# Two mixture routers that read the raw residual: row factor and shift applied to the logits

## The chip, the cores and the metric

One core of a Trainium2 chip runs the whole program. The metric is device time in microseconds (us) of one execution. TensorE (PE, with its weight loads PEld), VectorE (DVE), ScalarE (ACT), GpSimd (POOL) and the DMA-issuing SyncE queue (SP) run side by side and wait for each other by semaphores.

## What is computed

Two transformer blocks over 256 tokens of 1024 channels, in fp32. The first has differential attention, the second a sparse attention and an RWKV branch. Each ends in a mixture of experts (16 and 32 experts, top 2 within the best group), whose input is the residual normed by row, scaled and shifted by channel. The router's logits are a product of that input:

```python
h = modulate(rmsnorm(x, norm_ffn), sh2, sc2)   # x * r(row) * norm * (1 + sc2) + sh2
g_logits = t @ w_rg + b_rg                     # 4 groups
e_logits = einsum('td,dge->tge', t, w_re) + b_re
g_idx = argmax(g_logits); top_v, top_i = top_k(e_logits[g_idx], 2)
```

With `x` the raw residual, `r` the factor of a row, `a` and `s` the channel scale and shift, a logit is `sum_d (x_d r a_d + s_d) W_d = r * sum_d x_d (a_d W_d) + sum_d s_d W_d`.

## The kernel before

The residual `x3` holds the tokens in two tiles of 128 rows (t = 0, 1). In each block the last projection makes four pieces g of 512 columns, two for each tile, on TensorE (L1217 in `output_tensor`, L3518 in `merge_tensor`); VectorE's `residual` multiplies a piece by the gate (L1159) and adds it (L1161). After both pieces of a tile the norm runs: ScalarE squares with a row sum (L386) and takes the root (L391), VectorE makes the mean (L403), the reciprocal (L406) and the scaled tile (L408), which is stored in `xn3` with the channels in turned order (channel `8 q + c` at `c * 128 + q`), so that eight transposes (L423, `hT_tensor`) read contiguous columns. VectorE (L445) and ScalarE (L452) then copy four channel groups each, for both tiles at once, from the PSUM banks 4 to 7 to `hT` with scale and shift (`modc`, made by `fill_modc`, L697 to L699).

`router_tensor` multiplies `hT` by the router weights (L510; 8 matmuls over 256 tokens, in column strips of 32 or 64, so that four or two partial sums stand one below the other), ScalarE copies them (L521), and a product with `unused`, a stack of identities, adds them up and turns them for each tile (L515). An fp32 matmul is two instructions, a transpose one. `route_vector` adds the bias (L1406, L1761), searches the best group and experts, and makes the mask; TensorE meanwhile makes gate rows (L371 `ada_rows`, L318 `gate_row2`) and filler (`keep_busy`, L430, matmuls whose result is not used), counts places (L1387 to L1391, L1742 to L1746), and then `gather` (L1939, L1512) takes the tokens of the first experts from `xn3`.

Order on the queues: while TensorE computes piece g = 3, the first tile is normed; its transposes stand between g = 2 and g = 3. Behind g = 3 stand 17 (first router) or 24 (second) filler matmuls, the second tile's transposes, the router, the gate rows and 12 or 13 filler matmuls. In the first block `hT` is also the projection's left operand.

Expert weights stream through `ring` and `side`. In the first mixture two experts are in work at a time (project L1950, down L1958); their slots come free by `gate_used`, `up_used` and `down_used`, for which SyncE waits (L1886). In the second there are four at a time (opening project L1549, later L1531, down L1587), freed by `q_used`; some early loads wait for the gate rows and for the count of rounds (L1328). The router's weights are loaded by `load_router` (L1145 to L1149) before the projections' end.

Of the kernel before, what the change touches and what calls it, by code (L numbers as in the profile page):

```python
# [19 lines left out]
P = 128  # L20
S = 256
# [26 lines left out]
def build(nc, inp, out, debug=None, until=99):  # L48
    ctx = ExitStack()
    with ctx:  # L50
# [387 lines left out]
        HT_VECTOR, HT_SCALAR = (0, 1, 4, 5), (2, 3, 6, 7)  # L438

        def hT_vector(v, n, cs=HT_VECTOR):  # L440
            v.wait_ge(sem("modc_ready"), n + 1 + cs[-1] // 4)
            for c in cs:
                v.wait_ge(sem("hT_psum"), 4 * n + c // 2 + 1)
                dst, src, scale, shift = hT_args(n, c)
                v.tensor_scalar(dst, src, scale, shift, ALU.mult, ALU.add).then_inc(sem("hT_done_v"), 1)  # L445

        def hT_scalar(act, n, cs=HT_SCALAR):
            act.wait_ge(sem("modc_ready"), n + 1 + cs[-1] // 4)
            for c in cs:
                act.wait_ge(sem("hT_psum"), 4 * n + c // 2 + 1)  # L450
# [50 lines left out]

        def router_tensor(pe, k, ne):

            w, rw = router_width(ne), router_w(ne)
            tiles = P // w
            pe.wait_ge(sem(f"router{k}"), 64 if k == 0 else 48)
            for c in range(KC):
                hT_wait(pe, 2 * k + 1, c)
                j = c % tiles
                last = pe.matmul(ps[0][j * w:(j + 1) * w, 0:S], rw[:, c, :], hT[:, c, :], start=(c < tiles), stop=(c >= KC - tiles))  # L510
            last.then_inc(sem("part_psum"), 1)
            pe.wait_ge(sem("router_pick"), k + 1)
            pe.wait_ge(sem("part_out"), k + 1)
            for t in range(NT):
                last = pe.matmul(logits_of(ps[0], 4 + ne)[:, t, :], part_logits[:, t * P:(t + 1) * P], unused[:, 0:4 + ne], start=True, stop=True)  # L515
            last.then_inc(sem("logits"), 1)

        def router_scalar(act, k):

            act.wait_ge(sem("part_psum"), k + 1)  # L520
            act.activation(part_logits, ps[0][:, 0:S], ACT.Copy).then_inc(sem("part_out"), 1)  # L521
# [662 lines left out]
        def output_tensor(pe):  # L1184
# [17 lines left out]
            for g in range(4):  # L1202
# [27 lines left out]
        def output_scalar(act):  # L1230
            rms_scalar(act, 1, xn_sb, ("y1_x", 2, 4), apart=True)
            hT_scalar(act, 1)
            router_scalar(act, 0)

        def output_vector(v):
# [11 lines left out]
            for t in range(NT):  # L1247
                for g in (2 * t, 2 * t + 1):
                    residual(v, g, 0, "y1")
                if t == 0:  # L1250
# [4 lines left out]
                rms_vector(v, 1, t, xn3, perm=True)  # L1255
            hT_vector(v, 1)
# [87 lines left out]
        def route(k, ne, has_bg):  # L1344
# [33 lines left out]
            if True:  # L1378
# [22 lines left out]
                def route_vector(v):  # L1401
# [3 lines left out]
                    v.wait_ge(sem("logits"), k + 1)  # L1405
# [2269 lines left out]
```

## Time and profile before

| | us |
|---|---|
| median of 3 runs (lowest, highest) | 1225.77 (1225.26, 1228.4) |
| span of the profiled execution, first to last instruction | 1221.0 |
| median less this span | 4.8 |
| PE / DVE / ACT busy in the span | 1013.0 / 445.2 / 236.9 |
| mean DMA rate over the span | 332 GB/s |

The chain of work that ended last gives PE 57%, DMA 32% and DVE 6% of the span. In the profile "chain of waits" is that chain, followed back from the last instruction; "stretches" are busy times in a part of the span; PEclk is the granted TensorE clock as a share of full speed; a wait is put down to the releaser that came last. PE's busy time includes the end of each matmul and overlaps.

### The profile page before, as it was taken

How to read it: one execution, taken by the hardware profiler on the slowest of the kernel's cores; microseconds unless marked ns; L12 is line 12 of the kernel's file. 1: busy time of each engine (PE TensorE's matmuls, PEld its weight loads, DVE VectorE, ACT ScalarE, POOL GpSimd, SP SyncE). 2: the span in 40 equal slices, each digit the busy share in tenths (PEclk: the TensorE clock that was granted, in tenths of full speed). 3: DMA queues.
4: the chain of work that ended last, by engine and by line, in shares of the span. 5: the costliest groups of instructions: out<-in, count | busy, mean ns of one | idle time of the engine just before them, and what ended most of it. 6: DMA issues, size and time to landing. Idle time of an engine off the chain costs nothing.

```text
span 1221.0 us, 15288 instructions
## 1 busy us (share of the span) xinstructions
PE 1013.0 (83%) x6121; PEld 575.2 (47%) x6121; DVE 445.2 (36%) x1046; ACT 236.9 (19%) x587; POOL 41.6 (3%) x93
## 2 busy tenths in 40 slices
PE   6999999999999989999999999968474646464648
PEld 3578655444444447776788765523131212121213
DVE  1479756222211178877824553401010101101011
ACT  2233412112111132246212100311010101010101
POOL 0000100000000020100103200000000000000000
PEclk9999999999999999999999999979787868786878
DMA  9985987999999999223032369699999999999996
GB/s 343 357 308 210 396 339 311 393 426 427 429 429 428 422 389 406 70 101 138 1 95 94 124 223 402 248 427 418 429 419 428 419 429 420 427 420 428 422 426 271
DMA packets 80240, 405.74 MB, mean 332 GB/s; under 512 B 15834, under 2 KB 23319, under 8 KB 58553
## 3 DMA queue, kind: packets, MB, share of 16 engines
q1 hardware_dynamic: 80184, 404.99, 82.4%
q8 instruction: 37, 0.61, 0.2%
q14 instruction: 19, 0.15, 0.0%
HBM read 402.74 MB, written 2.23 MB: 332 GB/s over the span
## 4 chain that ended last, share of the span: by engine, by line
PE 57%; DMA 32%; DVE 6%; issue 2%; SPq 1%; ACT 1%; POOL 0%; POOLq 0%; DVEq 0%
DMA ring<-in_expert_w_gate 9%; PE ps L1950 7%; DMA side<-in_expert_w_up 6%; DMA ring<-in_expert_w_up 6%; PE ps L1531 6%; DMA side<-in_expert_w_down 5%; PE ps L788 4%; PE ps L3033 3%; PE ps L2231 3%; PE ps L1958 3%; DMA side<-in_expert_w_gate 2%; DMA ring<-in_expert_w_down 2%; PE ps L1217 2%; PE ps L3518 2%; PE ps L1939 2%
## 5 line engine op out<-in xcount | busy, mean ns | idle before, releaser
L1531 PE MATMUL ps<-ring,hT_sb 128*32 128x512 f32 x672 | 129.8, 745 | 158.6 <-DMA ring<-in_expert_w_gate 53.6
L1531 PEld LDWEIGHTS ps<-ring,hT_sb 128*32 128x32 f32 x672 | 33.2, 133 | 249.6 <-issue 249.6
L1950 PE MATMUL ps<-ring,hT_sb 128*64 128x512 f32 x448 | 113.2, 595 | 0.3 <-DMA ring<-in_expert_w_gate 0.2
L1674 DVE TENSOR_TENSOR tmp<-ps,tmp 128x512 f32<-128x512 f32 x8 | 5.5, 692 | 189.1 <-ACT tmp L1662 189.1
L1531 PE MATMUL ps<-side,hT_sb 128*32 128x512 f32 x224 | 64.6, 743 | 0.0
L788 PE MATMUL ps<-hT_sb,ring 128*128 128x256 f32 x256 | 60.0, 385 | 2.3 <-DVE hT_sb L445 2.3
L1653 ACT ACTIVATE hT_sb<-ps,modc 128x128 f32<-128x128 f32 x72 | 27.1, 456 | 171.2 <-PE ps L1512 171.2
L1950 PEld LDWEIGHTS ps<-ring,hT_sb 128*64 128x64 f32 x448 | 35.4, 137 | 52.0 <-issue 51.8
L1958 PE MATMUL ps<-ring,tmp 128*64 128x512 f32 x256 | 56.7, 595 | 0.0
L2231 PE MATMUL ps<-hT_sb,ring 128*128 128x256 f32 (+1 forms) x240 | 55.3, 383 | 0.0
L788 PEld LDWEIGHTS ps<-hT_sb,ring 128*128 128x128 f32 x256 | 47.0, 190 | 13.1 <-issue 5.7
L2044 ACT ACTIVATE hT_sb<-ps,modc 128x128 f32<-128x128 f32 x72 | 27.1, 457 | 108.2 <-PE ps L1939 108.2
L1662 ACT ACTIVATE tmp<-ps 128x512 f32<-128x512 f32 x8 | 4.8, 597 | 220.3 <-PE ps L1531 216.0
L2231 PEld LDWEIGHTS ps<-hT_sb,ring 128*128 128x128 f32 (+1 forms) x240 | 43.1, 185 | 8.6 <-issue 2.1
L3033 PE MATMUL ps<-hT_sb,ring 128*128 128x256 f32 x192 | 42.5, 380 | 0.0
L1587 PE MATMUL ps<-ring,tmp 128*32 128x512 f32 x344 | 39.8, 595 | 1.0 <-DMA ring<-in_expert_w_down 1.0
L1681 DVE TENSOR_TENSOR tmp<-ps,tmp 128x512 f32<-128x512 f32 x8 | 5.5, 691 | 93.4 <-PE ps L1531 89.7
L3033 PEld LDWEIGHTS ps<-hT_sb,ring 128*128 128x128 f32 x192 | 36.1, 190 | 5.4 <-issue 0.7
L1939 PEld LDWEIGHTS ps<-tmp,xn_sb 128*128 128x128 f32 x288 | 33.5, 192 | 6.5 <-issue 6.5
L262 DVE SCALAR_TENSOR_TENSOR acc<-side,cond,acc 128x1024 f32<-128x1024 f32 x28 | 35.8, 1280 | 0.7
L1939 PE MATMUL ps<-tmp,xn_sb 128*128 128x128 f32 x288 | 35.8, 278 | 0.0
L1512 PE MATMUL ps<-tmp,xn_sb 128*128 128x128 f32 x288 | 33.7, 275 | 0.0
(553 smaller groups left out, 1577.3 us busy)
## 6 DMA issues: line engine op xcount, KB each, us to landing
ring<-in_expert_w_gate SPq DMA_DIRECT2D x12, 4096.0 KB, 20.5
ring<-in_expert_w_down SPq DMA_DIRECT2D x22, 2048.0 KB, 17.3
ring<-in_expert_w_up SPq DMA_DIRECT2D x11, 4096.0 KB, 31.7
ring<-in_expert_w_up SPq DMA_DIRECT2D x18, 2048.0 KB, 16.1
ring<-in_expert_w_down SPq DMA_DIRECT2D x7, 4096.0 KB, 20.1
ring<-in_expert_w_gate SPq DMA_DIRECT2D x12, 2048.0 KB, 17.8
side<-in_ada_w SPq DMA_DIRECT2D x18, 1024.0 KB, 6.7
ring<-in_w_in SPq DMA_DIRECT2D x8, 2048.0 KB, 10.0
```

The source lines that it names most:

```text
L262: ins = v.scalar_tensor_tensor(a, w, s, a, ALU.mult, ALU.add)
L788: last = pe.matmul(qk_at(h, w), cell(2 * w + h // 4)[:, c, (h % 4) * P:(h % 4 + 1) * P], hT[:, c, :], start=(c == 0), stop=(c == KC - 1))
L1512: last = pe.matmul((gate_ps, up_ps)[half][:, (c % 4) * P:(c % 4 + 1) * P], xn3[:, t, c * P:(c + 1) * P], oh[:, t, :], start=(t == 0), stop ...
L1531: last = pe.matmul(bank[es, :], xg[:, c, es], w[e][:, c, :], start=(c == 0), stop=(c == KC - 1))
L1587: last = pe.matmul(out_ps[h][es, :], hidT[:, f, es], right, start=(f == 0), stop=(f == FC - 1))
L1653: last = act.activation(xg[:, c, :], (gate_ps, up_ps)[half][:, (c % 4) * P:(c % 4 + 1) * P], ACT.Identity, scale=modc[:, 2 * KC + c:2 * KC ...
L1939: last = pe.matmul((gate_ps, up_ps)[half][:, (c % 4) * P:(c % 4 + 1) * P], xn3[:, t, c * P:(c + 1) * P], oh[:, t, :], start=(t == 0), stop ...
L1950: last = pe.matmul(bank[e * SLOTS:(e + 1) * SLOTS, :], xg[:, c, e * SLOTS:(e + 1) * SLOTS], dst(e, j, par)[:, c, :], start=(c == 0), stop= ...
L1958: last = pe.matmul(out_ps[h][e * SLOTS:(e + 1) * SLOTS, :], hidT[:, f, e * SLOTS:(e + 1) * SLOTS], dst(e, 2, 0)[:, f, h * 512:(h + 1) * 51 ...
L2044: last = act.activation(xg[:, c, :], (gate_ps, up_ps)[half][:, (c % 4) * P:(c % 4 + 1) * P], ACT.Identity, scale=modc[:, 2 * KC + c:2 * KC ...
L2231: last = pe.matmul(ps[SHIFT_BANKS[m]][0:n, 0:S], p2(i)[:, c, o:o + n], hT[:, c, :], start=(c == 0), stop=(c == KC - 1))
L3033: last = pe.matmul(gate_bank(i)[:, 0:S], p2(GATE0 + m // 4)[:, c, (m % 4) * P:(m % 4 + 1) * P], hT[:, c, :], start=(c == 0), stop=(c == KC ...
```

## The change

The transposes read the unscaled residual (`xT_tensor`, every eighth column), so they don't wait for a norm. The router weights are multiplied by the channel scale on VectorE (`router_scale`, between the two last residual pieces). The shift's term is a product of its own on TensorE (`router_shift`, 8 matmuls whose left operand is one column of `modc`, broadcast) and is added to the bias. The row factor multiplies the logits (`add_logits`). The first tile is copied to `hT` by ScalarE in four pieces, the second by VectorE in four, both without scale or shift; the router's product and the adding up of its parts are split by tile. The filler behind piece g = 3 shrinks from 17 and 24 to 4 and 6 matmuls. The second tile's row factor is made later (mean square between VectorE's copies, root between ScalarE's copies of the two partial results), and ScalarE writes the normed second tile, for which the first gather now waits. `HT_TURNED` and the counts of `hT_psum` follow.

```diff
+        def router_scale(v, k, ne):
+            router_loaded(v, k)
+            rw, to = router_w(ne), router_scaled_w(ne)
+            scale = modc[:, 2 * KC:3 * KC].unsqueeze(2).broadcast_to((P, KC, router_width(ne)))
+            v.tensor_tensor(to, rw, scale, ALU.mult).then_inc(sem("router_vec"), 1)
...
+        def router_shift(pe, k, ne):
...
+            for c in range(KC):
+                last = pe.matmul(shift_logits(ne), modc[:, 3 * KC + c:3 * KC + c + 1].broadcast_to((P, P)), rw[:, c, 0:4 + ne],
+                                 start=(c == 0), stop=(c == KC - 1))
...
+        def xT_tensor(pe, k, t):
+            rows = x3[:, t, :].rearrange("p (q c) -> p c q", c=KC)
+            for c in range(KC):
+                o = (c % 2) * S + t * P
+                last = pe.transpose(ps[4 + c // 2][:, o:o + P], rows[:, c, :], ident[:, :])
+                if c == KC - 1 or t and c % 2:
+                    last.then_inc(sem("hT_psum"), 1)
...
+        def xT_scalar(act, k):
+            act.wait_ge(sem("hT_psum"), HT_TURNED[2 * k + 1] + 1)
+            for b in range(4):
+                dst, src = xT_parts(b, 0)
+                act.activation(dst, src, ACT.Copy).then_inc(sem("hT_done_a"), 1)
+
+        def xT_vector(v, k, b):
+            v.wait_ge(sem("hT_psum"), HT_TURNED[2 * k + 1] + 2 + b)
+            dst, src = xT_parts(b, 1)
+            v.tensor_copy(dst, src).then_inc(sem("hT_done_v"), 1)
+
+        def raw_scalar(act, k, n, scr, name):
...
+            square(0)
+            root(0)
+            if k == 0:
+                act.wait_ge(sem("y1"), 4)
+            xT_scalar(act, k)
+            square(1)
+            part(0)
+            root(1)
+            part(1)
+            act.wait_ge(sem("router_vec"), 2 * k + ROW_SCALED)
+            act.activation(xn3[:, 1, :].rearrange("p (c q) -> p c q", c=KC), x3[:, 1, :].rearrange("p (q c) -> p c q", c=KC),
+                           ACT.Copy, scale=small[:, 15:16]).then_inc(sem("xn_ready"), 1)
+
+        def raw_vector(v, k, n):
+            for b in range(3):
+                xT_vector(v, k, b)
+            v.wait_ge(sem("ssq"), NT * n + 2)
+            v.tensor_scalar(small[:, 11:12], small[:, 9:10], 1.0 / D, EPS, ALU.mult, ALU.add).then_inc(sem("ms_done"), 1)
+            xT_vector(v, k, 3)
+            v.wait_ge(sem("root"), NT * n + 2)
+            v.reciprocal(small[:, 15:16], small[:, 13:14]).then_inc(sem("router_vec"), 1)
+
+        def shifted_bias(v, k, ne, bias):
+            v.wait_ge(sem("router_psum"), 5 * k + SHIFT_MADE)
+            v_step(v.tensor_tensor(bias, shift_logits(ne), bias, ALU.add))
+
+        def add_logits(v, k, L, bias):
+            v.wait_ge(sem("router_vec"), 2 * k + ROW_SCALED)
+            v.wait_ge(sem("router_psum"), 5 * k + LOGITS_MADE[1])
+            for t in range(NT):
+                ins = v.scalar_tensor_tensor(L[:, t, :], logits_of(ps[0], L.shape[2])[:, t, :], small[:, 14 + t:15 + t], bias,
+                                             ALU.mult, ALU.add)
+            v_step(ins)
...
-            for c in range(KC):
-                hT_wait(pe, 2 * k + 1, c)
-                j = c % tiles
-                last = pe.matmul(ps[0][j * w:(j + 1) * w, 0:S], rw[:, c, :], hT[:, c, :], start=(c < tiles), stop=(c >= KC - tiles))
-            last.then_inc(sem("part_psum"), 1)
+            pe.wait_ge(sem("router_vec"), 2 * k + ROUTER_SCALED)
+            for t in range(NT):
+                for c in range(KC):
+                    if t and c % 2 == 0:
+                        pe.wait_ge(sem("hT_done_v"), 4 * (2 * k + 1) + c // 2 + 1)
+                    j = c % tiles
+                    last = pe.matmul(ps[2 * t][j * w:(j + 1) * w, 0:P], rw[:, c, :], hT[:, c, t * P:(t + 1) * P],
+                                     start=(c < tiles), stop=(c >= KC - tiles))
+                last.then_inc(sem("router_psum"), 1)
             pe.wait_ge(sem("router_pick"), k + 1)
-            pe.wait_ge(sem("part_out"), k + 1)
             for t in range(NT):
...
+                pe.wait_ge(sem("part_out"), 2 * k + t + 1)
+                pe.matmul(logits_of(ps[0], 4 + ne)[:, t, :], part_logits[:, t * P:(t + 1) * P], unused[:, 0:4 + ne],
+                          start=True, stop=True).then_inc(sem("router_psum"), 1)
...
                 if g == 2:
+                    pe.wait_ge(sem("oT_done_v"), 4)
+                    pe.wait_ge(sem("oT_done_a"), 4)
                     pe.wait_ge(sem("modc_ready"), 3)
-                    hT_tensor(pe, 1, 0)
-            keep_busy(pe, ps[4], 17)
-            hT_tensor(pe, 1, 1)
+                    pe.wait_ge(sem("y1_x"), 2)
+                    xT_tensor(pe, 0, 0)
+            router_shift(pe, 0, 16)
+            keep_busy(pe, ps[0], 4)
+            pe.wait_ge(sem("y1_x"), 4)
+            pe.wait_ge(sem("hT_done_a"), 8)
+            xT_tensor(pe, 0, 1)
             router_tensor(pe, 0, 16)
...
                     residual(v, g, 0, "y1")
+                    if g == 2:
+                        router_scale(v, 0, 16)
...
-                rms_vector(v, 1, t, xn3, perm=True)
-            hT_vector(v, 1)
+                    rms_vector(v, 1, 0, xn3, perm=True)
+            raw_vector(v, 0, 1)
...
                 pe.wait_ge(sem("oh_first" + n), 1)
+                pe.wait_ge(sem("xn_ready"), 4)
                 gather(0)
```

The second block's `merge_tensor`, `merge_scalar` and `merge_vector` change alike (`router_shift(pe, 1, 32)`, `keep_busy(pe, ps[0], 6)`, no wait for `y1`), and its first gather waits for `xn_ready` 8.

## Rows read from the trace of the kernel before

**Rows 1.** Chain of waits through the first router: start us, us, what, pieces.
```profile
170.34 6.88 PE ps L1217 x16
...
177.97 0.70 DVE x_sb L1161
...
180.50 1.15 DVE xn_sb L408
...
181.70 1.09 PE ps L423 x8
...
182.90 2.24 PE ps L510 x16
...
185.16 0.39 ACT tmp L521
...
185.69 0.59 PE ps L515 x4
```

**Rows 2.** Chain of waits from the second router to the first weight waits.
```profile
763.43 2.40 PE ps L510 x16
...
777.68 7.00 PE ps L1549 x64
...
804.59 9.89 issue
814.48 9.92 PE ps L1531 x64
```

**Rows 3.** Instructions in time: start us, us, engine line, form, [idle before <-releaser].
```profile
177.04 3.96 PE L430 MATMUL ps<-ident 128*128 128x128 f32 x34
...
177.25 0.69 DVE L1159 TENSOR_TENSOR tmp<-ps,gate_rows 128x512 f32<-128x512 f32 x1 [6.32 <-PE ps L1217]
...
182.25 1.90 DVE L445 TENSOR_SCALAR hT_sb<-ps,modc 128x256 f32<-128x256 f32 x4 [0.60 <-PE ps L423]
...
184.39 0.17 DVE L1403 MEMSET gate_t<- 128x132 f32 x1
...
185.56 1.28 ACT L1397 ACT_TABLE_LOAD   x1
...
756.93 5.52 PE L430 MATMUL ps<-ident 128*128 128x128 f32 x48
...
760.39 1.16 DVE L408 TENSOR_SCALAR xn_sb<-x_sb,small 128x1024 f32<-128x1024 f32 x1
...
762.29 1.04 PE L423 MATMUL ps<-ident,xn_sb 128*128 128x128 f32 x8
```

**Rows 4.** Stretches: length, busy us (instructions) by engine, PEclk, DMA share, GB/s.
```profile
182.00:186.30 4.30, 3.63 (x29) 2.19 (x28) 2.21 (x6) 3.05 (x6) 0.00 (x0) 1.00 1.00 425
...
198.00:203.70 5.70, 5.70 (x29) 1.75 (x25) 4.62 (x3) 1.53 (x2) 0.00 (x0) 1.00 0.01 4
764.00:768.80 4.80, 4.24 (x25) 2.51 (x24) 2.15 (x10) 2.59 (x5) 0.00 (x0) 1.00 0.07 26
814.00:825.00 11.00, 10.52 (x66) 3.19 (x67) 0.00 (x0) 0.58 (x1) 0.00 (x0) 0.72 1.01 432
```

**Rows 5.** Waits of the DMA-issuing queue (190-300, 755-900): us, times, longest.
```profile
SPq L1886 <- PE ps L1950: 62.2, 7, 15.3
...
SPq L1328 <- PE ps L318: 11.3, 1, 11.3
```

**Rows 6.** Groups by line and form, whole span: busy us, mean ns, idle.
```profile
L1676 DVE COPY tmp<-ps 128x256 f32<-128x256 f32 x8 | 3.4, 424 | 20.7 <-PE ps L1621 20.7
...
L3157 ACT ACTIVATE more<-ps 128x128 f32<-128x128 f32 x8 | 2.2, 277 | 11.6 <-PE ps L3059 11.6
```

**Rows 7.** Single lines' weight loads: ns min/median/max, first and last start.
```profile
L423 PEld LDWEIGHTS ps<-ident,xn_sb x64: 138/141/230, 12.8 to 762.9; 128*128 128x128 f32 x64
...
L1626 PEld LDWEIGHTS ps<-ident,tmp x32: 195/210/220, 792.9 to 1201.2; 128*128 128x128 f32 x32
```

**Rows 8.** Chain of waits near the start, 32-wide weights with 256 columns.
```profile
33.13 1.00 PE ps L355 x16
```

More of the change, by code:

```diff
@@ L500, in slots_times, with router_scaled_w, router_loaded @@
                                    slot_table(gate, col, n, slots), ALU.mult)
+        SHIFT_MADE, PART_MADE, LOGITS_MADE = 1, (2, 3), (4, 5)
+        ROUTER_SCALED, ROW_SCALED = 1, 2
+        def router_scaled_w(ne):
+            w = router_width(ne)
+            return tmp[:, 3328:3328 + KC * w].rearrange("p (c n) -> p c n", c=KC)
+        def router_loaded(eng, k):
+            eng.wait_ge(sem(f"router{k}"), 64 if k == 0 else 48)
+        def router_scale(v, k, ne):
[3 more added lines that the diff above has]
+            v.tensor_tensor(to, rw, scale, ALU.mult).then_inc(sem("router_vec"), 1)
@@ new lines, in xT_scalar, with square, root, part @@
+        def xT_scalar(act, k):
[8 more added lines that the diff above has]
+        def raw_scalar(act, k, n, scr, name):
+            def square(t):
+                act.wait_ge(sem(name + "_x"), 2 * t + 2)
+                act.activation(scr[:, t * D:(t + 1) * D], x3[:, t, :], ACT.Square,
+                               accum_out=small[:, 8 + t:9 + t]).then_inc(sem("ssq"), 1)
+            def root(t):
+                act.wait_ge(sem("ms_done"), NT * n + t + 1)
+                act.activation(small[:, 12 + t:13 + t], small[:, 10 + t:11 + t], ACT.Sqrt).then_inc(sem("root"), 1)
+            def part(t):
+                act.wait_ge(sem("router_psum"), 5 * k + PART_MADE[t])
+                act.activation(part_logits[:, t * P:(t + 1) * P], ps[2 * t][:, 0:P], ACT.Copy).then_inc(sem("part_out"), 1)
+            square(0)
[10 more added lines that the diff above has]
+                           ACT.Copy, scale=small[:, 15:16]).then_inc(sem("xn_ready"), 1)
@@ L505, in router_tensor @@
             tiles = P // w
[L506 to L511 removed]
+            pe.wait_ge(sem("router_vec"), 2 * k + ROUTER_SCALED)
[6 more added lines that the diff above has]
+                                     start=(c < tiles), stop=(c >= KC - tiles))
+                last.then_inc(sem("router_psum"), 1)
@@ L512, in router_tensor @@
             pe.wait_ge(sem("router_pick"), k + 1)
-            pe.wait_ge(sem("part_out"), k + 1)
             for t in range(NT):
[L515 to L521, printed above, removed]
+                pe.wait_ge(sem("part_out"), 2 * k + t + 1)
@@ L1404, in route_vector @@
                     v.wait_ge(sem("prio"), k + 1)
-                    v.wait_ge(sem("logits"), k + 1)
-                    v_step(v.tensor_tensor(L, logits_of(ps[0], NR), bias.unsqueeze(1).broadcast_to((P, NT, NR)), ALU.add))
+                    shifted_bias(v, k, ne, bias)
+                    add_logits(v, k, L, bias)
                     G = L[:, :, 0:NG]
@@ L1635, in quads_tensor @@
                 pe.wait_ge(sem("q_oh_first"), 1)
+                pe.wait_ge(sem("xn_ready"), 8)
                 gather(0)
@@ L1759, in route_vector @@
                     v.wait_ge(sem("prio"), k + 5)
-                    v.wait_ge(sem("logits"), k + 1)
-                    v_step(v.tensor_tensor(L, logits_of(ps[0], NR), bias.unsqueeze(1).broadcast_to((P, NT, NR)), ALU.add))
+                    shifted_bias(v, k, ne, bias)
+                    add_logits(v, k, L, bias)
                     G = L[:, :, 0:NG]
```

42 lines of the change are left out of this document (27 added, 15 removed).

## The prediction, made before the changed kernel was run

> **What bounds the kernel now.** Read the chain of waits first, then ask whether a microsecond won in it reaches the end. Both routers lie on the chain without a hole. In the first [rows 1] the last out-projection matmul ends at 177.22, VectorE adds the residual until 178.67, the tile is squared and its root and reciprocal made, VectorE scales it (180.50 to 181.65), TensorE turns it (181.70) and multiplies it by the router weights (182.90 to 185.14), ScalarE copies the result (185.16), and TensorE adds up the partial rows (185.69). In the second [rows 2, 3] the filler itself ends last: 48 instructions from 756.93 to 762.45, while the scaled tile was ready at 761.55. So the norm of the second tile holds the chain in one router and the length of the filler in the other.
>
> Would the end move with it? The stretches [rows 4] say yes. From 198 to 203.7 the DMA engines are at a share of 0.01, from 764 to 768.8 at 0.07: both expert streams have run dry there, and the queue that issues them waits for TensorE [rows 5], for the pairs' projection (L1950) in the first mixture and for the gate rows (L318) in the second. Both stand behind a router. Later the chain mostly waits for weights, but these transfers start from such releases. A router that ends earlier by d should shift all that follows by d, as long as d is less than the idle stretch (5.7 and 4.8 us).
>
> **The change, part by part.** TensorE's work is read as spacing: 34 filler instructions take 3.96 with the last one 0.275 long [rows 3], so (3.96 - 0.275) / 33 = 0.112.
>
> *Start of the second tile's transposes.* Gone from the path are square, root, reciprocal and scaling. TensorE now runs the shift's product (8 matmuls, 16 instructions with 128-wide weights) and a shorter filler, then waits for the residual and for ScalarE's four copies of the first tile. The trace has no such product. Its nearest row is the filler, 16 x 0.112 = 1.79; the other end is the reduction, 0.59 for four [rows 1], which includes the wait for its end: 2.36. I take 1.79, since the product is one stream like the filler. First router: 177.04 + 1.79 + 8 x 0.112 = 179.73, against 181.70. The residual is there at 178.67; the copies start with the last projection at 177.22 and take at most 4 x 0.39 (L521 [rows 1]), until 178.8. The added wait therefore costs nothing; behind it stand the transposes, the router, the gate rows and the filler, and VectorE's copies wait for the first of them. Second router: 756.93 + 1.79 + 12 x 0.112 = 760.06 against 762.29. Gains 1.97 and 2.23.
>
> *Turning unscaled rows.* The transposes now load every eighth element of the residual, where the scaled tile had been stored in turned order. The trace has weight loads with a step of four (L1626): 210 ns against 141 for the step of one [rows 7]. If none of it were hidden, 8 x 0.069 = 0.55 per tile; both tiles are on the path, the first one between two projections, so 0 to 1.1 per router. I take 0.3, since loads run beside the matmuls. A step of eight is not in the trace; as its upper end I take twice that, 2.2. Here the Trainium skill speaks against the change: its page "SBUF — State Buffer", in the section "Door 1: The DMA port swizzle", says that accesses which go to a new 16-byte line each time are penalised, and that fp32 may step by four for free. The rows agree that such a step costs, but already at four, where the page allows it. By the page alone the step of eight pays and its price is open, so the sum would lie anywhere between the two ends; by the row a step of eight costs what the step of four does.
>
> *From the transposes to the end of the router's product.* Before: 181.70 to 185.14 = 3.44 [rows 1], and 762.29 to 765.83 = 3.54 [rows 2, 3], because VectorE and ScalarE each write four 128x256 pieces with scale and shift (VectorE's end 1.90 after 182.25), and the last matmuls wait for the last piece. After: only the second tile is left, four plain copies on VectorE of 0.424 [rows 6], at most 1.70, with the mean square between them, 0.1. They begin 0.55 after the transposes, as now (181.70 to 182.25), and end 2.35 after them. TensorE may be later: 0.94 for the eight transposes (L423: 1.09 less the end of the last), then 32 instructions with half the columns. Nearest row: 16 instructions with 32-wide weights and 256 columns in 1.00 [rows 8], 0.0625 each; then 0.94 + 2.0 + 0.2 for the last to drain = 3.14. At half that price the copies end last, about 2.75; at the filler's 0.112 it would be 4.7. I take 3.0, close to the nearest row, since the columns are half as many. Gains 0.44 and 0.54, bounds -1.2 and +0.8.
>
> *The tail.* ScalarE's copy shrinks from 0.39 to the 0.28 of a 128x128 piece [rows 6]; of the reduction only the second tile's two instructions follow it, 0.59 - 2 x 0.11 = 0.37; VectorE applies the row factor in two instructions where it had one addition, between nothing and the 0.17 of a small one [rows 3], I take 0.10. Net gain 0.23 each.
>
> *Costed at nothing.* Scaling the router weights on VectorE (at most the 0.69 of a 512-column operation) goes into the 6.32 us that VectorE idles ahead of the last residual [rows 3]; a late load of these weights would hold that residual. ScalarE's norm of the second tile (VectorE took 1.15 for it) and the table load of 1.28 behind it [rows 3] start near 183.2 and end near 185.7; the exponential is wanted near 188.4 and the gather near 190.5, so the wait that TensorE gets ahead of the gather is met. Were that cover gone, each microsecond of it would be one of the kernel. What is late next is VectorE's queue: in the first router its reciprocal stands behind ScalarE's root, which is queued behind the first partial copy (179.73 + 0.94 + 1.0 + 0.2 + 0.5 = 182.4), then come two clears and the shift's addition of about 0.25 each, done near 183.3; the logits come near 183.8. So about 0.5 more could be won there and no more. No DMA is moved past another; the issues that wait for gate rows or rounds come earlier with them. TensorE's gate rows and filler behind the logits are as long as before and start from the same instant as VectorE's search, so they still meet.
>
> Sum: first router 1.97 - 0.30 + 0.44 + 0.23 = 2.34, second 2.23 - 0.30 + 0.54 + 0.23 = 2.70, together 5.0 us. The profiled span is 1221.0, so 1216.0 after it; the runs' median of 1225.77 lies 4.8 above that span, which gives 1220.8.
>
> **The rivals.**
> (a) TensorE becomes the bound: stepped loads at 1.1 to 2.2 per router, or router instructions at 0.112 (-1.7 each). That leaves 3.4 to 1.2 of the 5.0: 1222.4 to 1224.6, no change that can be told. For it: neither form is in the trace. Against it: loads are hidden beside matmuls, and the row with 32-wide weights is at 0.0625.
> (b) The first gain is swallowed by the weight stream and only the second router's 2.7 stays: 1223.1. For it: the chain later waits for weights in the same mixture. Against it: 5.7 us of idle transfers [rows 4] and a queue that waits for TensorE [rows 5].
> (c) Slower, by the clock. Place: behind the shorter filler TensorE's work is looser until the gate rows. The granted clock is 1.00, the full 2.4 GHz, around the first router, though TensorE is busy 3.63 of 4.30 us there; it is a mean of 0.72 of the two levels from 814 to 825 [rows 4], after 9.9 us in which TensorE had nothing [rows 2]. Price: there 64 instructions took 9.92 against 7.00 [rows 2], so 2.9 per fall for the first projection, and up to 4.5 more if gate rows and filler (some 4.5 us between reduction and mask) run at 1.2 GHz. It decides from 4.4 per router on ((5.0 + 3.7) / 2). In the middle of the ends, 5.2 per router, the time is 1231. Against it: the pauses that the change makes are below 1 us.
>
> **How the numbers follow.** A measurement can tell about 0.3% (3.7 us) from no change: faster is below 1222.1, slower above 1229.4. Forecast, with a gain of 3.7 or more: 0.71. (a) 0.14 and (b) 0.08, both within. (c) 0.07, slower. The predicted time is 1220.8. The lower end of the range has the stepped loads free (+0.3 each) and the product bound by the copies (+0.25 each), 6.1, and the 0.5 by which runs fall below their median: 1219.2, which I stretch to 1218.8 for the logits' tail, where 0.2 per router is an estimate from single rows. The upper end, 1225.0, takes in (a) and (b) and leaves (c) out. Faster 0.71, same 0.22, slower 0.07.
>
> **What will show it.** After the start of the shift's product (now of the filler), the second tile's transposes start 2.7 us later in the first router and 3.1 in the second (4.66 and 5.36 before), and the last reduction in the first router some 6.3 us later (8.65 before); the transposes' weight loads stand near 210 ns, VectorE's copies near 0.42; the idle stretch of the transfers ahead of the first pairs shrinks by the first router's gain. Wrong would be: loads far above 210 ns, a granted clock under 1.00 before the gather, a gather that waits for ScalarE's tile, or routers that end earlier while the end of the span does not move.

## The result and the profile after

The changed kernel takes 1216.68 us (median of 5 executions, 1215.3 to 1220.22) where the kernel before takes 1225.77 (5 executions too, 1223.61 to 1228.4): a ratio of 0.993, 95% interval 0.991 to 0.995. It is faster by 9.1 us, by more than the 0.3% bound. The forecast was faster, with 1220.8 and a range of 1218.8 to 1225.0: the sign came true, the size did not, and the time lies under the range. The profiled execution's span is 1213.5 us, 7.5 under that of the kernel before; its own time is 1215.3, so 1.8 us lie around the span.

First the chain of waits of the changed kernel through both routers (start us, us, what, pieces), the answer to [rows 1] and [rows 2]:

```profile
176.94 1.70 PE ps L532 x16
178.64 0.98 PE ps L430 x8
179.62 0.88 PE ps L541 x8
180.50 1.35 PE ps L624 x32
...
181.87 0.29 ACT tmp L576
...
182.73 0.40 DVE tmp L610 x2
...
187.01 0.21 DVE mask_t L1536
...
189.54 3.67 PE ps L2056 x32
...
753.78 1.71 PE ps L532 x16
755.49 1.42 PE ps L430 x12
756.91 0.88 PE ps L541 x8
757.78 1.90 PE ps L624 x32
...
760.60 0.43 DVE tmp L610 x2
...
767.67 3.71 PE ps L1628 x32
```

In the first router the shift's products (L532) start at 176.94, filler and transposes (L541) follow without a hole in this chain, and the router's products (L624) end at 181.85, where the kernel before came to 185.14. Behind them the chain is the logits (L610), VectorE's search, which ends with the mask (L1536), and TensorE's gather (L2056) at 189.54, where it was 193.04. In the second router the gather begins at 767.67 instead of 773.97.

Next the instructions in time of the changed kernel (start us, us, engine line, form, and the idle time before them with its releaser), against [rows 3]:

```profile
176.78 1.86 PE L532 MATMUL ps<-tmp,modc 128*128 128x20 f32 x16
...
179.46 1.04 PE L541 MATMUL ps<-ident,x_sb 128*128 128x128 f32 x8
179.88 1.09 DVE L561 COPY hT_sb<-ps 128x256 f32<-128x256 f32 x3 [1.48 <-PE ps L541]
...
180.43 0.80 PEld L624 LDWEIGHTS ps<-hT_sb,tmp 128*32 128x32 f32 x28
180.43 1.40 PE L624 MATMUL ps<-hT_sb,tmp 128*32 128x128 f32 x32
...
180.94 0.41 DVE L561 COPY hT_sb<-ps 128x256 f32<-128x256 f32 x1
...
181.41 0.14 PEld L624 LDWEIGHTS ps<-hT_sb,tmp 128*32 128x32 f32 x4 [0.18 <-DVE hT_sb L561]
...
182.04 2.15 ACT L587 ACTIVATE xn_sb<-x_sb,small 128x1024 f32<-128x1024 f32 x1
...
184.21 1.28 ACT L1513 ACT_TABLE_LOAD   x1
...
187.32 0.21 ACT L1513 ACTIVATE tmp<-tmp 128x8 f32<-128x8 f32 x1 [1.83 <-DVE tmp L1547]
...
753.62 1.87 PE L532 MATMUL ps<-tmp,modc 128*128 128x36 f32 x16
...
756.74 1.04 PE L541 MATMUL ps<-ident,x_sb 128*128 128x128 f32 x8
```

From the start of the shift's products (where the filler started before) to the transposes 2.68 and 3.12 us pass; it was 4.66 and 5.36. The four copies on VectorE last 0.41 to 0.42 each. In the first router the last of them ends at 181.35, and TensorE's last four products wait 0.18 us for it, which the chain's 1.35 us includes; in the second router the products show no such wait. ScalarE's norm of the second tile (L587) takes 2.15 us, the table load behind it ends at 185.49, and the exponential is wanted at 187.32.

The granted clock is 1.00 from 182 to 186 and from 757 to 762 us, so around the routers TensorE kept its full 2.4 GHz. The transfers that had run dry [rows 4] are idle for less: in the changed kernel's busy times by stretch (length, busy us of PE, PEld, DVE, ACT and POOL, PEclk, DMA share, GB/s) the eleven microseconds from 193 have a DMA share of 0.63, in the kernel before 0.38. Microsecond by microsecond the share is at or below 0.10 from 198 to 201 us, in the kernel before from 198 to 204.

```profile
193.00:204.00 11.00, 11.00 (x44) 3.94 (x43) 9.15 (x12) 3.38 (x6) 0.00 (x0) 1.00 0.63 235
182.00:186.00 4.00, 3.95 (x24) 2.89 (x24) 3.05 (x18) 3.47 (x3) 0.00 (x0) 1.00 1.00 414
757.00:762.00 5.00, 4.96 (x48) 3.70 (x47) 2.98 (x14) 2.64 (x4) 0.00 (x0) 1.00 0.72 300
```

### The profile page after: what moved, and what is told of

Same layout as the page of the kernel before. It is cut to its first block, busy times and chain, and to the rows that moved or that the text cites. A ratio compares the mean times of both kernels' runs of the same rounds, so it can differ in the third digit from the quotient of the medians.

```text
span 1213.5 us, 15290 instructions
## 1 busy us (share of the span) xinstructions
PE 1007.8 (83%) x6123; PEld 572.3 (47%) x6123; DVE 443.5 (37%) x1050; ACT 239.7 (20%) x591; POOL 41.5 (3%) x93
## 3 DMA queue, kind: packets, MB, share of 16 engines
HBM read 402.74 MB, written 2.23 MB: 334 GB/s over the span
## 4 chain that ended last, share of the span: by engine, by line
PE 56%; DMA 32%; DVE 7%; issue 2%; SPq 1%; ACT 1%; POOL 0%; POOLq 0%; DVEq 0%
DMA ring<-in_expert_w_gate 11%; DMA ring<-in_expert_w_up 9%; PE ps L2067 7%; PE ps L1647 6%; DMA ring<-in_expert_w_down 5%; PE ps L898 4%; PE ps L3151 3%; PE ps L2349 3%; DMA side<-in_expert_w_up 3%; PE ps L2075 3%; DMA side<-in_expert_w_down 2%; PE ps L1327 2%; PE ps L3636 2%; PE ps L2056 2%; PE ps L1703 2%
## 5 line engine op out<-in xcount | busy, mean ns | idle before, releaser
L2056 PEld LDWEIGHTS ps<-tmp,xn_sb 128*128 128x128 f32 x288 | 33.5, 192 | 6.5 <-issue 6.5
L2056 PE MATMUL ps<-tmp,xn_sb 128*128 128x128 f32 x288 | 35.8, 278 | 0.0
L1802 DVE TENSOR_TENSOR hT_sb<-ps,gate_rows 128x512 f32<-128x512 f32 x8 | 5.5, 692 | 77.6 <-PE ps L1703 77.6
```

Source lines behind the costliest of these rows:

```text
L2056: last = pe.matmul((gate_ps, up_ps)[half][:, (c % 4) * P:(c % 4 + 1) * P], xn3[:, t, c * P:(c + 1) * P], oh[:, t, :], start=(t == 0), stop ...
```

## The experiments

Theories when they began. A: the change does what the prediction says and nothing else; its gain is the 6.2 us that the two profiles show between shift and gather (3.24 in the first router, 2.99 in the second), and the rest of the 9.1 lies outside. B: there is a further effect behind the routers, in the expert streams or at the end. The rivals of the prediction stand beside them.

**again**: the changed kernel once more.

> The changed kernel itself, timed again beside the kernel before. Theory A (shift only): the two routers are 3.2 and 3.0 us shorter in the profiles, all else moves along unchanged, and what the first comparison showed beyond that (9.1 between the medians) is scatter of the runs: 6 us less than before, ratio near 0.995. Theory B (something more): behind the routers the weight stream or the output also becomes faster each time: 9 us less, ratio near 0.9925.

1216.04 us (1214.3 to 1219.38), ratio 0.9928 [0.9905, 0.9951], span 1212.6. The gain is there again, and so are the gathers (189.56 and 767.34).

**late_again**: the changed kernel with both gains handed back as a longer filler.

```diff
-            keep_busy(pe, ps[0], 4)
+            keep_busy(pe, ps[0], 18)
...
-                keep_busy(pe, ps[0], 6)
+                keep_busy(pe, ps[0], 19)
```

> The changed kernel with the filler ahead of the second tile lengthened from 4 to 18 and from 6 to 19 matmuls, 3.1 and 2.9 us more of TensorE, so that both gathers start where they did before the change. A: time within 1 us of the kernel before; gathers near 193 and 774 us. B: still 2.5 to 3 us below the kernel before.

1224.96 us (1221.18 to 1228.13), ratio 0.9984 [0.9967, 1.0002]. The first gather stands at 192.83 us, 15.72 behind the shift's start instead of 12.60, the second 16.80 behind it instead of 13.89: 6.0 us are handed back. The median gives back 8.9 of the 9.4 us to the kernel before of the same chip (1225.47), 2.9 more than the filler. The interval covers both theories, and the profiled execution (1227.25) carries a fallen clock in a place that no router touches, of which more below. So how much of the time hangs on the routers has to be read from profiles and not from this median. The lowest execution stays 1.2 us under the lowest of the kernel before (1222.37): something small is left, and later experiments find it at the output's store.

**first_only** and **second_only**: one router as changed, the other as before.

```diff
-                        xT_tensor(pe, 1, 0)
-                router_shift(pe, 1, 32)
-                keep_busy(pe, ps[0], 6)
...
-                xT_tensor(pe, 1, 1)
-                router_tensor(pe, 1, 32)
+                        hT_tensor(pe, 3, 0)
+                keep_busy(pe, ps[4], 24)
+                hT_tensor(pe, 3, 1)
+                old_router_tensor(pe, 1, 32)
```

(first_only; second_only has the old form in the first router.)

> The change in the first router alone, the second as before. A: 3.2 us less than before; in the profile the first gather comes 3.2 us sooner after the projection and the second as before. B, if the extra gain hangs on the first router: 5 or more less. If the weight stream swallowed the first gain (the rival of the prediction): no less than before.

> The change in the second router alone, the first as before. A: 3.0 us less than before. B, if the extra gain hangs on the second router and the stream behind it: 5 or more less.

1221.36 us, ratio 0.9968 [0.995, 0.9986], and 1220.07 us, ratio 0.9961 [0.9943, 0.9979]: 4.1 and 5.4 us under the kernel before of the same chip (1225.47), together 9.5 where the whole change gave 9.4. Each router's stretch is that of its kernel to 0.01 us (shift to gather 12.59 and 13.88; in the old form, second tile's transposes to gather 11.34 and 11.52). That the two sums agree is partly luck: both kernels also have the faster store of the output described below (0.95 us), so the sum counts it twice, and the medians scatter by more than the rest. The two profiles in which no clock falls say it more directly. From the start of the first router's filler or shift to the second's 576.84 us pass in the changed kernel and 579.89 in the kernel before, and from there to ScalarE's last copy of the output 456.30 against 459.52. The gains of 3.24 and 2.99 arrive as 3.05 and 3.22: the weight stream swallows neither, and rival (b) falls.

**before_again**: the kernel before, for a second profile.

> The kernel before once more, for a second profile. The two profiled spans differ by 7.5 us, of which 6.2 lie in the two routers and 0.96 behind the last matrix product: from the end of ScalarE's last addition to the end of the span 4.55 us passed in the kernel before and 3.6 in the changed one. If that is scatter of the output's store and no trait of the kernel, this profile shows 3.6 there, the first gather near 193.0 and the second near 774.0 us (later by 3 to 5 us each where the granted clock fell ahead of it). If it is a trait, 4.5 again.

Span 1220.1, gathers at 192.85 and 774.00. The end is as slow as in the first profile: 4.53 us from ScalarE's last copy of the output (the expectation calls it an addition) to the end of the span. So it is a trait of this kernel. The DMA view of the last microseconds shows it; first this kernel from 1214 us, then the changed one from 1208:

```profile
DMA packets 289, 1.06 MB, mean 132 GB/s; under 512 B 32, under 2 KB 32, under 8 KB 288
...
q14 instruction: 1, 0.01, 0.2%
out_x<-x_sb SPq DMA_DIRECT2D x2, 512.0 KB, 3.9
```

```profile
DMA packets 288, 1.05 MB, mean 150 GB/s; under 512 B 32, under 2 KB 32, under 8 KB 288
...
out_x<-x_sb SPq DMA_DIRECT2D x2, 512.0 KB, 2.9
```

In the kernel before one packet of the kind "instruction" comes while the output is being stored, and the store lands 3.9 us after its issue instead of 2.9. The changed kernel has no such packet there.

**extra_waits**: does that fetch hang on the number of instructions alone?

```diff
             def merge_scalar(act):
                 act.wait_ge(sem("stage_cleared"), 1)
+                for _ in range(16):
+                    act.wait_ge(sem("stage_cleared"), 1)
```

(and the same in merge_vector and merge_sync of the kernel before.)

> The kernel before with 16 more waits on a semaphore that is long set, on each of VectorE, ScalarE and SyncE, at the start of the last stage of the second block (about 700 us, where these engines idle). Both profiles of the kernel before show a fetch of instructions (queue 14, one packet) 1.8 us after the last store of the output was issued, and the store lands 3.9 us after its issue; in every other profile no fetch falls there (none, or one 2.4 us ahead of the store) and it lands after 2.9 us. Theory: where this fetch falls depends only on how many instructions the engine has run, so 0.96 us of the 7.5 between the two profiled spans is an accident of the instruction count. Then with 16 instructions more the fetch comes earlier and the store lands after 2.9 us, and 3.6 us pass from ScalarE's last addition to the end of the span instead of 4.5; the routers are as in the kernel before (first gather near 193.0 us). Rival: the slow store belongs to something else in the kernel before; then it is 3.9 and 4.5 again.

```profile
DMA packets 288, 1.05 MB, mean 150 GB/s; under 512 B 32, under 2 KB 32, under 8 KB 288
...
out_x<-x_sb SPq DMA_DIRECT2D x2, 512.0 KB, 2.9
```

The packet is gone from the end, the store lands after 2.9 us, 3.61 us pass from the last copy to the end, and the first gather is at 193.00 as before. (The span itself, 1222.7, carries a granted clock of 0.92 from 540 to 560 us, of which more below.) Waits that do nothing take 0.9 us off the kernel's end. The other profiles agree: before_hold has the packet beside the store and 3.9 us again; first_only and second_only have one more than 2 us ahead of the store, and all other variants have none there: all of these land after 2.9. This part of the changed kernel's gain is an accident of its instruction count. Which engine's instructions are fetched there was not tried.

**plain_turns**: both tiles turned from neighbouring columns (the line serves both; the expectation speaks of the second, which is the one that is read).

```diff
-                last = pe.transpose(ps[4 + c // 2][:, o:o + P], rows[:, c, :], ident[:, :])
+                last = pe.transpose(ps[4 + c // 2][:, o:o + P], x3[:, t, c * P:(c + 1) * P], ident[:, :])
```

> The changed kernel with the second tile's residual turned from whole neighbouring columns, not from every eighth one. It leaves out the order of the channels, so the second tile's logits are those of wrong channels and what the router picks and the experts load differs: only the stretch up to the second tile's logits is read, no time. Theory: the stepped loads (185 to 193 ns each for 141) lie beside the transposes and cost nothing. Then the loads fall to 141 ns, the eight transposes take 1.04 us as before, and from their start to the end of the router's products 2.39 us pass in the first router as in the changed kernel. Rival, as the prediction had it: the steps cost 0.30 us, and the stretch shortens to about 2.1 us.

Groups of TensorE's weight loads from 179 to 182 us (busy us, mean ns of one, idle), the changed kernel and then this one:

```profile
L541 PEld LDWEIGHTS ps<-ident,x_sb 128*128 128x128 f32 x8 | 1.0, 188 | 0.0
```

```profile
L540 PEld LDWEIGHTS ps<-ident,x_sb 128*128 128x128 f32 x8 | 0.9, 141 | 0.0
```

The step costs 47 ns a load, and none of it arrives: in both kernels the eight transposes take 0.87 to 0.88 us of the chain and the products 1.35. The kernel before, with a step of one, took 1.04 for its eight (L423 [rows 3]), and the changed kernel 1.04 (L541).

**wide_strips**: the first router with weight strips of 64 columns.

```diff
-            return 32 if 4 + ne <= 32 else 64
+            return 64
```

> The changed kernel with the first router's weights cut into strips of 64 columns, as the second's are, where 32 hold them. Theory: the price of one of the router's 32 passes goes by the strip's width, 0.042 us at 32 and 0.06 at 64, and the prediction took the wide one's price for both; then the first router's products take 1.90 us instead of 1.35, from the transposes' start to their end 2.9 us pass (2.39 in the changed kernel) and the first gather comes 0.55 us later, near 190.1. Rival: the difference between the routers lies in what they read (modulation, buffers); then the first router's products stay at 1.35 us.

```profile
177.27 1.69 PE ps L532 x16
...
180.82 1.92 PE ps L624 x32
...
190.44 3.67 PE ps L2056 x32
```

The 32 products take 1.92 us instead of 1.35, and the gather comes 13.17 us after the shift instead of 12.60. So the strips make the difference between the routers; their width and their number, four or two, change together here. The 0.042 us a product at 32 columns is not TensorE's alone, since it holds the wait of 0.18 us for VectorE's last copy: the first 28 of the changed kernel's weight loads take 0.80 us. The 0.06 at 64 columns has no such wait.

**norm_three_times**: ScalarE's norm of the second tile made three times.

```diff
+            for i in range(2):
+                act.activation(xn3[:, 1, :].rearrange("p (c q) -> p c q", c=KC), x3[:, 1, :].rearrange("p (q c) -> p c q", c=KC),
+                               ACT.Copy, scale=small[:, 15:16]).then_inc(sem("part_out"), 1)
+                act.wait_ge(sem("part_out"), 4 * k + 3 + i)
...
-                pe.wait_ge(sem("part_out"), 2 * k + t + 1)
+                pe.wait_ge(sem("part_out"), 4 * k + t + 1)
```

> The changed kernel with ScalarE's norm of the second tile made three times over (the same values; 4.3 us more of ScalarE per router, and two waits on itself). In the changed kernel the norm (2.14 us) and the table load (1.28 us) behind it end at 185.49 and 763.34 us, and ScalarE then waits 1.83 and 2.11 us for VectorE's search before the exponential at 187.32 and 765.45. If the prediction is right that the norm costs nothing, there is this much cover and no more: with 4.3 us more the exponentials come some 2.5 and 2.2 us later, near 189.8 and 767.7. The gather products, which wait for the normed tile and the picks but not for the exponential, then begin within 0.3 us of the changed kernel's, 12.6 and 13.9 us after the start of the shift's products, unless the norm's own end (188.5 instead of 184.2) or the gates set them: then they come up to 2.5 us later. Rival, that the norm already sets the gather: 4.3 us later.

```profile
182.28 4.34 ACT L588 ACTIVATE xn_sb<-x_sb,small 128x1024 f32<-128x1024 f32 x2
186.66 2.15 ACT L591 ACTIVATE xn_sb<-x_sb,small 128x1024 f32<-128x1024 f32 x1
188.83 1.28 ACT L1517 ACT_TABLE_LOAD   x1
190.12 0.21 ACT L1517 ACTIVATE tmp<-tmp 128x8 f32<-128x8 f32 x1
```

```profile
177.18 1.69 PE ps L532 x16
...
189.79 3.67 PE ps L2060 x32
```

The exponential comes at 190.12, after the gather has begun, and the gather still stands 12.61 us behind the shift (second router 13.90): the gather loses no time with 4.3 us more of ScalarE. The cover is larger than the wait ahead of the exponential had suggested.

**no_filler**: the second tile's transposes without filler ahead of them.

```diff
-            keep_busy(pe, ps[0], 4)
...
-                keep_busy(pe, ps[0], 6)
```

> The changed kernel without the filler between the shift's products and the second tile's transposes (4 products in the first router, 6 in the second). In the changed kernel the second tile's residual is written at 178.40 and 755.23 us and the shift's products end at 178.64 and 755.49, but the transposes begin at 179.46 and 756.74. If the filler now sets their start, they begin at about 178.6 and 755.5 less the first gain, the first gather comes near 188.7 us (189.54 in the changed kernel) and the second near 765.5 (767.67), and the median is about 2.1 us under the changed kernel's 1216.4: 1214.3. The rival: the filler holds TensorE's granted clock for the router, which then falls to its lower level in the stretch 178 to 187 us; the 32 products' 1.35 us doubles and the time is 1217.5 or more. A third reading: ScalarE's mean squares and factor of the second tile, which start from the same residual, are late next, and only the logits' wait moves: gathers within 0.3 us of the changed kernel's, time unchanged.

1215.84 us (1212.93 to 1219.22), ratio 0.9913 [0.9887, 0.994]. The filler did set the transposes: shift to gather falls to 11.72 us in the first router (by 0.88) and to 12.56 in the second (by 1.33), at a granted clock of 1.00 there. VectorE's queue did not become the bound: the shift's addition is done at 181.30 us, 0.40 ahead of the logits, as in the changed kernel. But of these 2.2 us the median shows 0.2 to 0.8 (changed kernel 1216.04 and 1216.68). The six executions lie in two groups, 1212.9 to 1214.0 and 1217.7 to 1219.2, and the profiled one (1219.22) has a fallen clock in a place that no router touches:

```profile
540.00:560.00 20.00, 17.30 (x95) 11.77 (x95) 12.07 (x39) 7.07 (x23) 0.00 (x0) 0.91 0.11 35
560.00:580.00 20.00, 20.00 (x75) 15.70 (x74) 14.86 (x20) 12.80 (x21) 0.00 (x0) 0.74 0.48 177
```

The stretch from 560 to 580 stands at 0.74 in late_again, plain_turns and norm_three_times and at 0.76 in first_only; second_only and wide_strips have 0.91 from 540 to 560; in both profiles of the kernel before and of the changed kernel all is 1.00. It is the end of the second block's sparse attention, where TensorE has just waited several times for VectorE's copies (0.44 to 0.89 us at a time, from 548 to 559). The profiles at 1.00 have the same waits, so these do not decide alone whether the clock falls.

**hold_clock** and **short_hold**: the changed kernel with filler in these waits, 25 products or 9.

```diff
+                    if u in (12, 13, 16):
+                        keep_busy(pe, ps[u % 4], {12: 2, 13: 3, 16: 2}[u])
                     if u >= 1:
                         av(u - 1)
...
+                keep_busy(pe, ps[0], 2)
                 pe.wait_ge(sem("sa_o"), 16)
```

(short_hold; hold_clock has 4, 4, 6, 6 at u = 12, 13, 15, 16 and 5 behind the loop.)

> The changed kernel with 25 filler products more (128x128 into banks that are free by then) in the last four units of the second block's sparse attention, where TensorE waits 0.44 to 0.89 us at a time for VectorE's copies, between 547 and 560 us. Nothing in the routers is touched. Theory: the scatter of some 4 us between executions of one kernel comes from a fall of the granted clock behind these waits (0.74 to 0.91 of full speed in 20 us stretches between 540 and 580 us of three profiled executions, 1.00 in the others), and the loosely filled stretch is what lets it fall. Then all executions come to lie between 1214 and 1217.5, the upper group (1217.7 to 1220.2) is empty, the highest lies under 1218, and the median is about 1215.5. Rival: the clock falls for another reason or in another place; then both groups remain, the median stays at 1216.4, and runs over 1218 are still some 3 in 10.

> The changed kernel with 9 filler products (instead of 25) in TensorE's waits for VectorE between 548 and 559 us. With 25 all nine executions lay within 2.8 us and none showed a fallen clock, but the fillers themselves, 0.22 us each where 0.11 had been assumed, lasted 5.7 us in waits of 2.6, and the stage ended some 2.9 us later. Theory: 9 products of 0.22 us fit into the waits (0.44, 0.89, 0.67 and 0.58 us), hold the clock as well and cost at most 0.3 us; all executions lie between 1214.3 and 1217.5, median 1215.8. Rival: what held the clock was the length of the filling; then runs over 1218 come back, 3 in 10, and the median stays at 1216.4.

hold_clock: 1219.08 us (1218.02 to 1220.83), ratio 0.9948 [0.9931, 0.9965]. The scatter shrank to 2.8 us, but the filler was too long and cost more than it held; a product had been taken at 0.11 us, half of its 0.22. short_hold: 1215.99 us, all six executions within 1215.13 to 1216.6, ratio 0.9919 [0.9899, 0.9939]. The upper group is empty; as about a third of the changed kernel's executions lie there, six without one could still be luck.

```profile
540.00:560.00 20.00, 19.00 (x120) 13.87 (x118) 13.63 (x45) 8.58 (x28) 0.00 (x0) 1.00 0.08 20
560.00:580.00 20.00, 19.98 (x98) 16.66 (x99) 18.57 (x21) 15.90 (x24) 0.00 (x0) 1.00 0.53 192
```

**before_hold**: the same nine products in the kernel before (the same edit).

> The kernel before with the same 9 filler products in the second block's sparse attention that held the clock of the changed kernel (six executions within 1.5 us, median 1215.99). Theory: the 9.1 us between the medians are 7.5 us of the change itself (6.2 in the routers, 0.96 at the store, 0.3 of scatter in what lies between) and 1.6 of the clock, which falls in some 4 of 10 executions of the kernel before and in 3 of 10 of the changed one. With the clock held the kernel before then loses its upper group (1227 to 1229), its median falls to about 1223.3, and the two held kernels lie 7.3 us apart. Rival: the change itself gives 9 us; then the median stays at 1225 or above.

1223.34 us, twelve executions within 1222.53 to 1224.16, ratio 0.9977 [0.9962, 0.9991] to the kernel before beside it (1221.7 to 1229.93). Here twelve of twelve stay out of the upper group, in which 9 of the 17 executions beside them lie (above 1226.5). With the clock held on both sides the two kernels are 7.35 us apart. They were timed on different chips, on which the lowest executions of the kernel before differ by 0.7 us, so that figure is not surer than this. What is left of the 9.1 between the medians, 1.75 us, is put down to where each median falls in its scatter: of the kernel before 13 of 29 executions beside again lay above 1226.5, of the changed kernel 4 of 11 above 1217.5. That each of these had a fallen clock is argued from the profiled ones and not shown.

**no_filler_short_hold**: both edits.

> The 9 filler products of the second block's sparse attention together with the routers without their filler ahead of the second tile's transposes. Without that filler the six executions lay in two groups, 1212.9 to 1214.0 and 1217.7 to 1219.2, and the profiled one showed the clock at 0.74 in the stretch 560 to 580 us. Theory: with the clock held only the lower group is left: median 1213.6, none over 1216. Rival: both groups remain, median 1215.8.

1214.95 us (1213.91 to 1217.45), ratio 0.9913 [0.9892, 0.9934], the lowest median of all, 1.1 to 1.7 us under the changed kernel; the intervals of the two overlap. It is 1.3 above what was expected, and one execution lies over 1216. Against short_hold on the same chip the median shows 1.0 of the 2.2 us. Its profiled execution (1215.59) lost time in another place: the shift starts at 179.40 us instead of 176.94, and the granted clock was 0.84 from 20 to 30 us, near the start of the program. From the shift to the end of the span it takes 1034.5 us where short_hold takes 1037.3, so the routers' gain does arrive there. That the other executions over 1215 have the same cause was not shown.

## Why the prediction missed

Its main mechanism held: a router ends earlier, everything behind shifts by it, and ScalarE's and VectorE's new work is covered. Four steps did not: two terms of the sum were mis-sized, the distance from the span to the median was taken to stay, one effect was not in the sum, and the reserve behind the change was put too low. By its steps (first and second router, us; the tail is measured up to the gather):

| step | put at | measured |
|---|---|---|
| start of the second tile's transposes | 1.97, 2.23 | 1.98, 2.24 |
| turning unscaled rows | -0.30, -0.30 | 0, 0 |
| from the transposes to the product's end | 0.44, 0.54 | 1.05, 0.60 |
| tail | 0.23, 0.23 | 0.21, 0.15 |
| sum | 2.34, 2.70 | 3.24, 2.99 |

*Turning.* The step failed in "I take 0.3, since loads run beside the matmuls". The load does grow, to 188 ns, as it does with a step of four (210 [rows 7]), but the spacing of the transposes does not change, and plain_turns shows the same stream with loads of 141. The sentence's own reason called for nothing, which was also the end that the range kept. The Trainium skill's page "SBUF — State Buffer" (section "Door 1: The DMA port swizzle") has a penalty for each access to a new 16-byte line; the 188 ns agree that there is one for a step of eight, and the chain shows that this kernel doesn't pay it here.

*Product.* The step failed in "I take 3.0, close to the nearest row". Measured: 2.39 in the first router, 2.94 in the second. The row [rows 8] had 32-wide weights and 256 columns at 0.0625 us an instruction, and the prediction let the halved columns earn nothing, in both routers alike. With 32-wide strips TensorE is fast enough that VectorE's copies end last, the case for which the prediction had named 2.75: they end 1.89 us after the transposes' start, not 2.35, as they begin sooner (0.42 for 0.55) and overlap (all four and the mean square in 1.47 for 1.80). With 64-wide strips TensorE is the bound at 0.06, near the row's price. wide_strips shows that the strips make the difference: they move the first router by 0.57. One price served two forms; that it fitted the second router, whose width the row did not have, was luck, and for the first it was too high.

*From the span to the median.* The step failed in "The profiled span is 1221.0 ... the runs' median of 1225.77 lies 4.8 above that span". The sum gave a span of 1216.0, measured was 1213.5; so 2.5 of the 4.1 us by which the time was missed lie in the sum, and 1.6 in this distance, which was 3.2 after the change. Around a span lie 1.7 to 2.0 us in all but three of the executions that give both (2.3 to 2.7 there). The other 3 us of the 4.8 were scatter, since the profiled execution, by this estimate at some 1222.8, was below all five of the kernel before. before_hold puts the kernel before at 1223.3 without its upper group. A gain read from one profile should have been set against the medians only with that scatter in the range: its lower end had 0.5 for it, where 1.75 is left over.

*Not in the sum.* The fetch at the output's store: 0.95 us, shown by extra_waits. With it the parts are 6.2 in the routers, 0.95 at the store, 0.2 to 0.3 outside both and 1.75 left over, which the clock would explain: 9.1.

*Costed at nothing.* The norm on ScalarE took 2.15 us where VectorE's 1.15 had been taken, and is covered, with at least 4.3 to spare for the gather. VectorE's queue was not late next: the shift's addition was expected near 183.3 and was done at 182.32, 0.4 ahead of the logits. Residual and copies were there before the filler ended, as the added wait needed: the filler itself held another 0.88 and 1.33 us (no_filler). So the step "about 0.5 more could be won there and no more" failed too: VectorE's steps follow the transposes and moved with them.

*Rivals.* (a) falls: the stepped loads cost nothing and a product took 0.042 to 0.06 us, not 0.112. (b) falls with the 3.05 us of the first gain that reach the second router. (c) has no fall of the clock at a router in any profile here, without the filler either; the clock does fall in some executions, but near 560 us, in variants of both kernels, and once from 20 to 30 us.

## What to carry to other kernels

Compare a predicted gain with a profile first and with medians only after the scatter is explained: find in a slower execution's profile the stretch where it differs, as here the clock at 560 us. A sum of two medians that fits to 0.1 us proves little when each scatters by several. Price a small product by a row of the same weight width and column count, then ask again which engine ends last, and let a longer weight load count only where the matmuls' spacing shows it. Look at the last store for a fetch of instructions: here a microsecond came and went with the number of instructions.

## What the runs showed of the hardware

ScalarE's scaled copy of 1024 fp32 elements a partition took 2.15 us when it read every eighth element; its square with a row sum over the same tile in order took 1.06 (L567). VectorE pays for the step too: its scaling with the same stepped read took 1.15, the same operation on 1024 elements in order 0.75 (both in the kernel before):

```profile
L408 DVE TENSOR_SCALAR xn_sb<-x_sb,small 128x1024 f32<-128x1024 f32 x4 | 4.6, 1151 | 0.1
L256 DVE TENSOR_SCALAR acc<-side,cond 128x1024 f32<-128x1024 f32 x4 | 3.0, 747 | 0.0
```

With one fetched packet of instructions beside it the store of 1.05 MB landed 3.9 us after its issue (three profiles), without one after 2.9 (thirteen).

The granted clock fell to a mean of 0.74 of full speed between 560 and 580 us in some executions and not in others, behind waits of TensorE below 0.9 us each. With nine products of 0.22 us in these waits it was 1.00 there in all three profiles, and the 6 and 12 executions of the two held kernels lie within 1.5 and 1.6 us of one another. That the products are the cause rests on this comparison; six and twelve executions are few.
